# Merge and output product in one stage, branch buffers in two pairs, first weights prepared in the delta stage

**Trace summary.** How to read it: one execution, slowest core, us unless ns; L and a number is a source line. 1 busy time by engine, 2 the same in 40 slices (tenths; PEclk the granted TensorE clock), 3 DMA queues, 4 the chain that set the end, 5 groups by cost and what they waited for, 6 DMA issues and landing times. The chain is left out here.

```text
span 3649.8 us, 43634 instructions
## 1 busy us (share of the span) xinstructions
PE 2946.5 (81%) x15946; PEld 2408.1 (66%) x15946; DVE 1740.9 (48%) x2185; ACT 1142.3 (31%) x1869; POOL 1133.0 (31%) x500
## 2 busy tenths in 40 slices
PE   4979797888788839887968888798896885697886
PEld 2858686676666628766856777677774764585665
DVE  6136465555474441256331546456554562234643
ACT  2113133554434303331011222254553432233111
POOL 2332321322244412045344323223332543202441
PEclk9989897999889869999989989799997987898997
DMA  4241412222143345453322322312222343455332
GB/s 134 81 110 59 109 52 79 85 80 86 52 137 135 127 112 150 128 197 112 121 79 88 98 86 70 95 57 80 86 86 92 125 150 111 120 142 188 127 121 104
DMA packets 402890, 388.06 MB, mean 106 GB/s; under 512 B 90944, under 2 KB 341440, under 8 KB 402752
## 3 DMA queue, kind: packets, MB, share of 16 engines
q1 hardware_dynamic: 364544, 300.26, 28.2%
q10 hardware_dynamic: 38208, 85.99, 6.4%
HBM read 253.99 MB, written 132.19 MB: 106 GB/s over the span
## 5 line engine op out<-in xcount | busy, mean ns | idle before, releaser
L200 PE MATMUL pair<-h_hi,w_hi 128*128 128x512 f32 x1792 | 767.0, 428 | 253.5 <-ACT ev L215 120.5
L200 PE MATMUL pair<-h_lo,w_hi 128*128 128x512 f32 x1792 | 729.5, 407 | 0.0
L200 PE MATMUL pair<-h_hi,w_lo 128*128 128x512 f32 x1792 | 725.2, 405 | 0.0
L200 PEld LDWEIGHTS pair<-h_hi,w_hi 128*128 128x128 f32 x1792 | 359.7, 201 | 374.1 <-issue 127.7
L184 POOL TENSOR_TENSOR w_hi<-w_stage,masks 128x1024 fp32r<-128x1024 f32 x108 | 283.2, 2622 | 813.5 <-PE pair L200 674.4
L200 PEld LDWEIGHTS pair<-h_lo,w_hi 128*128 128x128 f32 x1792 | 358.7, 200 | 79.6 <-issue 9.1
L200 PEld LDWEIGHTS pair<-h_hi,w_lo 128*128 128x128 f32 x1792 | 355.1, 198 | 80.2
L215 ACT ACTIVATE ev<-pair 128x512 f32<-128x512 f32 x224 | 132.4, 592 | 504.7 <-PE pair L200 504.6
L186 POOL TENSOR_TENSOR w_lo<-w_stage,w_hi 128x1024 fp32r<-128x1024 f32 x108 | 271.5, 2514 | 8.5
L153 PE MATMUL pair<-h_hi,w_hi 128*128 128x512 f32 x576 | 184.3, 402 | 66.2 <-DVEq L2054 28.5
L1093 ACT ACTIVATE diff_p<-pair,diff_stat 128x1024 f32<-128x1024 f32 x128 | 142.9, 1116 | 206.2 <-DVE diff_stat L1166 201.7
(11 more groups left out here) (281 smaller groups left out, 5789.2 us busy)
## 6 DMA issues: line engine op xcount, KB each, us to landing
w_stage<-in_w_in SPq DMA_DIRECT2D x132, 512.0 KB, 4.8
proj<-ev ACTq DMA_DIRECT2D x132, 512.0 KB, 2.6
gate<-proj SPq DMA_DIRECT2D x48, 512.0 KB, 3.4
prep_x<-proj SPq DMA_DIRECT2D x24, 512.0 KB, 5.6
diff_vx<-proj SPq DMA_DIRECT2D x18, 512.0 KB, 4.7
diff_xr<-proj SPq DMA_DIRECT2D x72, 128.0 KB, 3.9
prep_g<-gc_rows SPq DMA_DIRECT2D x16, 512.0 KB, 3.7
qd_t<-prep_eg SPq DMA_DIRECT2D x16, 512.0 KB, 3.2
```

Source lines behind the costliest of these rows:

```text
L200: last = nc.tensor.matmul(bank(self.banks[half]), a[s][:, c, :], b[:, c, w], start=(c == 0 and n == 0), stop=(c == KC - 1 and n == 2))
```

**Timings so far.**

- Time, median of 3 runs: 3640.46 us (3636.86 to 3644.86)
- The profiled execution: time / span: 3651.54 us / 3649.8 us
- TensorE busy: 2946.5 us, 81% of the span
- VectorE / ScalarE / GpSimd busy: 1740.9 / 1142.3 / 1133.0 us
- Mean granted TensorE clock: 0.896
- Stretch of merge, first / second layer: 1538 to 1734 us / 3318 to 3512 us
- TensorE busy in these: 146.86 us of 196 / 148.78 us of 194

**Reference program.**

```python
y_a = einsum('bse,ed->bsd', o_a * silu(a_z), w_bo_a[l])        # 512 -> 1024
y_b = einsum('bse,ed->bsd', o_b * silu(b_z), w_bo_b[l])
o_c = rmsnorm(o_fwd + o_bwd, c_norm_g[l])                        # by head of 128
y_c = einsum('bse,ed->bsd', o_c * silu(c_z), w_bo_c[l])
merged = gates[0] * y_a + gates[1] * y_b + gates[2] * y_c        # gates = sigmoid(...)
x = x + einsum('bsd,de->bse', merged, w_out[l])
```

**Modification.** In the delta stage, after its own weights, the first two units of w_bo_a are loaded and split. `merge` and `add_output` become one stage, `merge_output`, whose iterations 0 to 11 are the branch units and 12 to 15 the units of w_out, all unrolled. Branch inputs have two sets of buffers, in which branch_lo lies where the branch was; a branch is loaded in four parts, each with a semaphore of its own. Branch 1 is split head by head during branch 0, branch 2 during branch 1. The loads come in another order, weights one iteration ahead; OD (the forward direction) is loaded by head instead of whole. TensorE waits for m_lo block by block at the first unit of w_out.

```diff
 # delta_rule, sync, at the end of its loads
+                    for s in range(2):
+                        sp.wait_ge(q["side_lo"], START + N_GATE - PREPARED - 1 + s)
+                        sp.dma_start(w_stage[s][:, 0:4, :], w_l[:, :, s * P:(s + 1) * P]).then_inc(q[f"next_in{s}"], 16)
 # delta_rule, gpsimd, at its end
+                    for s in range(2):
+                        stage, hi, lo = (w[s][:, 0:4, :] for w in (w_stage, w_hi, w_lo))
+                        pool.wait_ge(q[f"next_in{s}"], START + 16)
+                        pool.wait_ge(q["side_sum"], START + 2 * (N_GATE - PREPARED - 1 + s))
+                        nc.gpsimd.tensor_tensor(hi, stage, bcast(ones, 4), ALU.mult).then_inc(q["next_hi"], 1)
+                        pool.wait_ge(q["next_hi"], START + s + 1)
+                        nc.gpsimd.tensor_tensor(lo, stage, hi.bitcast(F32), ALU.subtract)
 # buffers of the merge
-                branch = sb("branch", [P, 4, S])
-                o_hi, o_lo = sb("branch_hi", [P, 4, S], F32R), sb("branch_lo", [P, 4, S], F32R)
+                for b in (1, 0):
+                    o_hi[b] = sb(f"branch_hi{b}", [P, 4, S], F32R)
+                    o_lo[b] = nc.alloc_sbuf_tensor_at(f"branch_lo{b}", [P, 4, S], F32R, offset=top[0])
+                    branch[b] = sb(f"branch{b}", [P, 4, S])
 # sync (before: weights and gate of a slot together, OD whole, branch 1 after branch 0)
-                    load_branch(0)
-                    loads(0, 0)
-                    sp.dma_start(OD[:], o_dir[0].rearrange("h p s -> p h s")).then_inc(q["fwd_in"], 16)
-                    load_head(0)
-                    with sp.Fori(1, 4) as i:
-                        load_head(i)
-                        loads(0, i)
-                    sp.wait_ge(q["o_lo"], START + 4)
-                    load_branch(1)
+                    def gates(i, s):
+                        sp.wait_ge(q[f"out{s}"], START + i)
+                        sp.dma_start(gate[s][:], proj[N_PLAIN + 2 * i + s]).then_inc(q[f"t_in{s}"], 16)
+                    def load_branch(br):
+                        for k in range(4):
+                            sp.dma_start(branch[br][:, k, :], gated[4 * br + k]).then_inc(q[f"in{br}{k}"], 16)
+                    def load_head(h):
+                        sp.wait_ge(q["summed"], START + h)
+                        sp.dma_start(OD[:, h, :], o_dir[0, h]).then_inc(q["head_in"], 16)
+                        sp.dma_start(BWD[:], o_dir[1, h]).then_inc(q["head_in"], 16)
+                        sp.wait_ge(q["z_gate"], START + h)
+                        sp.dma_start(Z[:], proj[U_CZ + h]).then_inc(q["z_in"], 16)
+                    load_branch(0)
+                    for s in range(2):
+                        gates(0, s)
+                    load_head(0)
+                    for s in range(2):
+                        weights(1, s)
+                    load_branch(1)
+                    for i in range(1, OUT):
+                        for s in range(2):
+                            gates(i, s)
+                        if i < 4:
+                            load_head(i)
+                        for s in range(2):
+                            weights(i + 1, s)
 # tensor
+                    for i in range(LAST):
+                        ...
+                            if i < OUT:
+                                first = i % 4 == 0 and s == 0
+                                product(pe, pairs[s], w_hi[s], w_lo[s], o_hi[br % 2], o_lo[br % 2], 4,
+                                        ready=(lambda k: pe.wait_ge(q["o_lo"], START + 4 * br + k + 1)) if first else None)
+                            else:
+                                first = i == OUT and s == 0
+                                product(pe, pairs[s], w_hi[s], w_lo[s], h_hi, h_lo, KC,
+                                        ready=(lambda k: pe.wait_ge(q["m_lo"], START + k + 1)) if first else None)
+                            if br == 0 and s == 0:
+                                pe.wait_ge(q["squared"], START + i + 1)
+                                ... the head's sum of squares: 2 matmuls, as before
 # vector
+                    for i in range(OUT):
+                        br, h = i // 4, i % 4
+                        ... head's sum and z gate (branch 0), evictions of both slots, as before
+                        if br == 0:
+                            low(1, h)
+                            ... normed, as before
                         if br == 1:
+                            dve.wait_ge(q["normed"], START + h + 1)
+                            nc.vector.tensor_tensor(branch[0][:, h, :], OD[:, h, :], ZT[:, h, :], ALU.mult)\
+                                .then_inc(q["gated"], 1)
+                            low(2, h)
```

More of the change, by code:

```diff
@@ L1485, in delta_rule @@
                                  "o0", "o1", "o_out0", "o_out1", "o_put00", "o_put01", "o_put10", "o_put11"]
-                       + Side.SEMS, Side.AHEAD, nc.sbuf_top) as (block, q):
+                       + Side.SEMS + ["next_in0", "next_in1", "next_hi"], Side.AHEAD, nc.sbuf_top) as (block, q):
                 top[0] = after_kv
@@ L1584, in _ @@
                                 step_inputs(c + 2, d)
+                    w_l = w_bo_a.rearrange("l (k p) e -> l p k e", p=P)[ds(l, 1)].rearrange("o p k e -> (o p) k e")
+                    for s in range(2):
+                        sp.wait_ge(q["side_lo"], START + N_GATE - PREPARED - 1 + s)
+                        sp.dma_start(w_stage[s][:, 0:4, :], w_l[:, :, s * P:(s + 1) * P]).then_inc(q[f"next_in{s}"], 16)
                 @block.gpsimd
@@ L1816, in _, with merge_output @@
                                 last.then_inc(q[f"s{d}"], 1)
[L1818 to L1824, removed]
-                merged = sb("merged", [P, KC, S])
-                branch = sb("branch", [P, 4, S])
-                o_hi, o_lo = sb("branch_hi", [P, 4, S], F32R), sb("branch_lo", [P, 4, S], F32R)
+        def merge_output(l):
+            with Phase("merge", ["in00", "in01", "in02", "in03", "in10", "in11", "in12", "in13", "o_hi", "o_lo",
+                                 "w_in0", "w_in1", "w_hi0", "w_hi1", "w_lo0", "w_lo1", "t_in0", "t_in1", "sum0", "sum1",
+                                 "out0", "out1", "added0", "added1", "m_hi", "m_lo", "g_in", "g_half", "head_in", "z_in",
+                                 "summed", "squared", "total", "log", "root", "tanh", "z_gate", "normed", "gated",
+                                 "x_in0", "x_in1", "put0", "put1", "x_squared", "x_sq"],
+                       {"w_lo0": 1, "w_lo1": 1}, nc.sbuf_top) as (block, q):
+                merged = sb("merged", [P, KC, S])
+                o_hi, branch, o_lo = [None, None], [None, None], [None, None]
+                for b in (1, 0):
+                    o_hi[b] = sb(f"branch_hi{b}", [P, 4, S], F32R)
+                    o_lo[b] = nc.alloc_sbuf_tensor_at(f"branch_lo{b}", [P, 4, S], F32R, offset=top[0])
+                    branch[b] = sb(f"branch{b}", [P, 4, S])
                 gate = [sb(f"gate{s}", [P, S]) for s in range(2)]
+                sq = gate
                 over = [h_start]
@@ L1841, in merge, with weights @@
                 flat = lambda pair: pair[:].rearrange("p a b -> p (a b)")
-                one = lambda ap: ap.rearrange("p o s -> p (o s)")
-                unit = lambda t, h: one(t[:, ds(h, 1), :])
+                OUT = 12
+                LAST = OUT + KC // 2
                 @block.sync
                 def _(sp):
+                    def weights(i, s):
+                        sp.wait_ge(q[f"w_lo{s}"], START + i)
+                        if i < OUT:
+                            j, w, kc = 2 * (i % 4) + s, w_bo[i // 4], 4
+                        else:
+                            j, w, kc = 2 * (i - OUT) + s, w_out, KC
+                        w_l = w.rearrange("l (k p) e -> l p k e", p=P)[ds(l, 1)].rearrange("o p k e -> (o p) k e")
+                        sp.dma_start(w_stage[s][:, 0:kc, :], w_l[:, :, j * P:(j + 1) * P]).then_inc(q[f"w_in{s}"], 16)
+                    def gates(i, s):
[10 more added lines that the diff above has]
+                        sp.dma_start(Z[:], proj[U_CZ + h]).then_inc(q["z_in"], 16)
@@ L1860, in load_branch @@
[L1860 to L1868, removed]
@@ L1870, in _ @@
-                    load_branch(0)
-                    loads(0, 0)
-                    sp.dma_start(OD[:], o_dir[0].rearrange("h p s -> p h s")).then_inc(q["fwd_in"], 16)
-                    load_head(0)
-                    with sp.Fori(1, 4) as i:
-                        load_head(i)
-                        loads(0, i)
-                    sp.wait_ge(q["o_lo"], START + 4)
-                    load_branch(1)
-                    for br in (1, 2):
-                        with sp.Fori(4 * br, 4 * br + 4) as i:
-                            loads(br, i)
@@ new lines, in _ @@
+                    load_branch(1)
+                    for i in range(1, OUT):
```

(152 more changed lines are left out.)

99 lines of the change are left out of this document (removed).

**Outcome.** Run time stayed within half a per cent, down by 0.49%.

| | before | changed |
|---|---|---|
| Time, median of 5 runs | 3640.46 us (3636.86 to 3644.86) | 3621.37 us (3616.15 to 3633.54) |
| Ratio | 1 | 0.9951, 95% interval 0.9931 to 0.9972 |
| Profiled execution's span | 3649.8 us | 3631.8 us |
| TensorE busy | 2946.5 us | 2951.3 us |
| Mean granted clock | 0.896 | 0.899 |

The change makes the kernel 19 us faster, 0.5%. TensorE's busy time rose although it does the same 15946 matmuls, so more of them ran at the lower clock. The first fence is the timeline of TensorE in the first layer of the changed kernel: the rows that answer to the earlier trace rows, and the ones that are new. Columns are start, length, instruction, and in brackets the idle time before it with its releaser.

What follows compares the result with a forecast made beforehand. TensorE was taken to bound the merge, so idle TensorE and the low clock behind it were the time to win. Terms summed to -24 us per layer, -48 for two layers: 3592 us, range 3566 to 3616.

Steps and rivals of the forecast that it cites:

- end of delta to first branch product: Start of merge: smaller branch load lets splitting begin about 5 us earlier; -4.5 us per layer after 1 us for semaphores.
- branch 0: Inside branch 0: weight waits go (-4 us), late head loads cost +9 us; net +5 us per layer.
- change to branch 1, and branch 1: Branch 0 to 1: new pair is split ahead, saving the 5.2 us gap and the clock; -7.5 us per layer.
- change to branch 2, and branch 2: Branch 1 to 2: head 3 still processed behind last product, 6 to 9 us against 4 us covered; only -3.5 us.
- border, and w_out: Stage border: no barrier, w_out's split overlaps the last product; 14.1 us becomes about 1, with the clock -14.5 us.
- The step that failed: Branch 0: head loads behind gates(i, 1) make sum and square 2 to 3 us late, three times; +9 us, perhaps lower clock.
- The added work of GpSimd: Delta stage: GpSimd's four added operations slow VectorE and the stage; +1 us per layer.
- The strongest way to the other side: Late head loads stall TensorE 10 us each at low clock, both layers, branch gaps stay: +60 or more, near 3655 us.

**Why the prediction was wrong.**

The prediction was 3592 us, a gain of 48 us; the kernel took 3621.4 us, a gain of 19. The direction was right, the size wrong, and mainly by one term. TensorE's timelines of the first layer, cut at the same points, give the terms (product start to product start, or to the end of the last pair of matmuls):

| Part of a layer | before, us | after, us | measured | predicted |
|---|---|---|---|---|
| end of delta to first branch product | 18.97 | 13.36 | -5.6 | -4.5 |
| branch 0 | 59.7 | 82.7 | +22.9 | +5 |
| change to branch 1, and branch 1 | 51.1 | 43.5 | -7.6 | -7.5 |
| change to branch 2, and branch 2 | 52.5 | 48.4 | -4.1 | -3.5 |
| border, and w_out | 103.7 | 88.8 | -14.8 | -14.5 |
| end of w_out to the next layer's first product | 26.2 | 29.0 | +2.8 | no term |
| sum | | | -6.4 | -25 |

In the second layer the same parts are -5.7 at the start, +24.9 in branch 0 (62.0 to 86.9 us), -8.1, -2.8 and -14.0: -5.7 in all up to the end of w_out, where the first layer has -9.2. The one part that had no term, +2.8 us ahead of the next layer's first product, is mostly given back: the wait for its second block of h_lo is 2.52 us before and 0.50 after, and some 20 us later the changed kernel is only 0.7 us behind.

**The main cause of the measured outcome: with its head loads in a good place the change gains 53 to 56 us, and the place that it gave them in the load queue costs 35 to 40 us of that.** With the loads of heads 1 to 3 moved ahead of the gate loads and nothing else changed, the kernel took 3581.8 us instead of 3621.4 (0.9855 of the kernel before instead of 0.9951). With the opposite move alone in the kernel before, the head loads put behind the gate loads, it took 3673.1 us instead of 3637.9.

**The step that failed.** The prediction named this mechanism: head loads behind gate loads that wait for an eviction, the square late at three heads. What it had wrong is the size of this term: 2 to 3 us each, +9 us for a layer with the clock. The idle times were 5.48, 6.36 and 6.79 us, and head 0, whose loads wait for no eviction, waited 3.19 us against 1.44 before: counted from the end of the delta stage, TensorE's first product ended 6.2 us earlier and the square of head 0 only 4.5. All idle time in branch 0 went from 5.4 us to 21.8, and TensorE needed 60.95 us instead of 54.38 for the same matmuls. The waits for weights and small gaps that went are 3.4 us of the 5.4 (forecast: 4), so the late squares cost about 26 us in this layer where +9 stood. Three things were left out of the size:

- The landing was taken as 3.3 us, the median of the kernel before, where the backward load of heads 1 to 3 goes out by itself. In the change a gate, the forward, the backward direction and z leave within 1.8 us of each other: the backward loads of heads 1 to 3 landed 5.4, 6.2 and 6.6 us after their issue, and the medians for the three head loads are 4.8, 6.5 and 7.3 us. With one of the loads taken out of the group (the forward directions loaded early in one transfer) the waits were 1.1 to 2.0 us shorter. The Trainium skill ("DMA: Bandwidth & Descriptors", section "Anatomy of one DMA — SWDGE (gpsimd) path") gives, for loads issued from GpSimd, about 2.0 us fixed plus the bytes at 436 GB/s. An estimate from that page's figures, with three loads of 512 KB taken as if they were one, is 2.0 + 3 * 1.2 = 5.6 us from the first issue to the last landing; from the gate's issue at 1566.92 to the backward direction's landing at 1573.14 the trace has 6.2 us. The page's path is not the one used here, and the page's fit is for one load; the two figures are 0.6 us apart.
- ScalarE takes the tanh of z before the square, and z is the last load of the three: the square began 1.1 us after the sum's end at heads 1 to 3. With the square first, the waits were 0.7 to 1.3 us shorter. Take from 5.48, 6.36 and 6.79 us what the landings had over 3.3 us (2.1, 2.9 and 3.3 us) and this 1.1 us, and 2.3, 2.3 and 2.4 us are left, the 2 to 3 us of the prediction. So the late issue was sized rightly, and the longer landing, the tanh and most of the clock were missing.
- The clock. Each sum of squares ran at a low clock, 3.5 to 3.8 us against 1.9 to 2.0, and the first pair of branch matmuls behind it took 1.15 to 1.84 us against 1.02 to 1.04; the granted clock of branch 0 fell from 0.96 to 0.81. The prediction said "may lower the clock"; it did at every head. The Trainium skill ("TensorE: Matmul & The Clock Gate", section "What's actually happening") has the half rate of 1.2 GHz as the state after idling and 2.4 GHz as the one after work; these rows agree.

The landing itself costs nothing once the loads leave early: in the run at 3581.8 us the backward loads landed no sooner (median 6.8 us), and heads 1 to 3 waited 1.70 us each, by the trace on VectorE, which splits a block of branch 1 ahead of the sum.

**The steps that held.** The start gained 5.6 us for 4.5 predicted. ScalarE's first split comes 10.9 us behind the delta stage's last matmul instead of 14.3, which is 3.4 us; the other 2.2 us go, by the two traces, to the prepared weights, since before the change w_lo was the last thing TensorE waited for there. The change to branch 1 has no wait left, which gives 5.2 us and the low clock, -7.6 for -7.5. In branch 2 the last gated head is late by 3.08 us, which the prediction had as a wait of 2 to 5 us, -4.1 for -3.5. The border gave 14.8 us for 14.5. A run in which TensorE waited there for all blocks of h_lo took 3637.7 us, 15 us of the gain gone over both layers, so about half of this term is w_out starting under the last evictions, and the other half came with the second stage that is gone. These terms other than the border's are read from the two traces and were not tried one by one. Two of the prediction's sums are rounded loosely: the start's own figures (5 us less 1) give 4 us, and the border's (13.1 us and 2 to 3 for the clock) 15 to 16. Neither bears on the miss.

Two layers of the predicted terms without branch 0's head loads come to -66 us; the kernel with the loads moved is at -56 by the medians (3637.9 to 3581.8), -53 by the ratio. Branch 0 is what is missing: it took 63.2 us there in each layer, against 59.7 and 62.0 before, where these terms have it 4 us shorter. That is 12.7 us, from head 0's wait of about 3 us with the low clock behind it and from 1.70 us at each other head.

**The added work of GpSimd** in the delta stage was given +1 us per layer. From the first load of `delta_raw` to TensorE's last matmul of the stage, the first layer has 245.4 us before and 241.7 after, the second 242.2 and 241.7: no loss is seen. The 3.7 us in the first layer cannot be told from scatter: the same stretch took 241.4 us in the trace of the other run without GpSimd's added work, and 242.9 to 244.5 us in four other runs with it. A loss of 1 us could not be seen in that either.

**The strongest way to the other side** was this same mechanism at 10 us per head, to 3655 us. It came at about 6 us per head in all, enough to take two thirds of the gain and not the sign.

**What stays open:** why the backward loads of heads 2 and 3 land later than that of head 1. The later first product of the next layer is no steady effect of the change: behind w_out it came after 29.0 us in the changed kernel, but after 26.2 us in the run with ScalarE's square first and 26.5 us in the one with the head loads moved, against 26.2 us before the change.

**What to carry to other kernels.**

When loads are put in a new order in one queue, write down for each what its issue now waits for, in time, and what the load was hidden behind before: here the load of head 1 had left 12 us ahead of its use and now left 5 us ahead, and this order of loads cost 35 to 40 us. A wait in front of one load is a wait for all behind it, so loads whose buffers are free early go first. Size the landing by the group that leaves together. Add the clock's price to idle time on TensorE: here each sum of squares behind an idle time of 3.19 us and more took 1.5 to 1.9 us longer.

**What the runs showed of the hardware that was not expected.**

- Three loads of 512 KB issued one behind the other from one queue landed in medians of 4.8, 6.5 and 7.3 us; the second of them, which mostly went by itself in the kernel before, took 3.3 us there.
- The same idle time of 3.08 us, before the same product of branch 2, was followed by the low clock in the changed kernel (first pair of matmuls 1.22 us long, the next ones 1.05) and not in the run in which ScalarE took the square before the tanh (0.73 us; row below, TensorE's timeline). In the run with the head loads moved, one and the same execution shows both: 1.22 us in the first layer, 0.73 us in the second. So the length of an idle time alone did not tell whether the clock fell: before w_out 1.49 and 2.68 us were not followed by the low clock, while behind the first product of branch 0, which had itself begun at the low clock, 2.45 us were (the sum of squares took 3.35 us). In branch 0, at the changes of branch and before w_out, every idle time of 4.35 us and more in these traces was followed by the low clock.

```profile
1675.46 0.73 PE L153 MATMUL pair<-branch_hi,w_hi 128*128 128x512 f32 x2 [3.08 <-DVE branch_lo L1996]
```
